# Final sums of two token tiles moved to TensorE, and 52 filler products in place of 16 around the first gather

## The chip, the cores and the metric

The kernel runs on one core of a Trainium2 chip. TensorE (PE) multiplies, VectorE (DVE), ScalarE (ACT) and GpSimd (POOL) do elementwise work, and SyncE (SP) issues most transfers. Each engine works through its own queue in order and waits for others on semaphores. The metric is the device time of one execution in microseconds. TensorE's clock has two levels, 1.2 and 2.4 GHz; the profile shows the granted clock as a share of the full one.

## What is computed

One layer on 512 tokens of width 1024: RMSNorm, an input projection, two mixers (Mamba-2 SSD and HGRN2), an output projection with a residual, then a mixture of 16 experts of which each token uses two, a second residual and a final RMSNorm. What the change touches is this part of the reference, cut:

```python
def hier_moe(h, router_group, router_expert, w_gate, w_up, w_down):
    # g_w: weight of the best of 4 groups; top_w, top_i: the best 2 of its 4 experts
    combine = jnp.sum(jax.nn.one_hot(expert_id, N_EXPERTS, dtype=f32)
                      * (g_w[:, None] * top_w)[..., None], axis=1)
    def expert_step(acc, inp):
        wg, wu, wd, c = inp
        hid = jax.nn.silu(t @ wg) * (t @ wu)
        return acc + c[:, None].astype(t.dtype) * (hid @ wd), None
    ...
    x = x + hier_moe(h, ...)
    return rmsnorm(x, final_norm_w)
```

## The kernel before

All matrices are float32. Where precision matters, a factor is split in a high part (rounded by ScalarE) and a low part (the difference, made by VectorE or GpSimd), and three products are summed; a product of 128x512 of such parts is one instruction. A plain float32 product, as of the fillers, is two.

The front (to about 277 us) is projection, mixers, output projection and router logits. Then the routing is worked out by VectorE in small steps, and TensorE turns its tables into lists: `find_all` gives the list of tokens of each expert (for the gathers), `find_targets` the rows to which each expert's results go (for the scatters). Tokens are handled in 4 tiles of 128 (`TT`), experts in the order 0 to 15, up to 112 tokens each (`CAP`); if one had more, further rounds would run (`later_rounds`: each engine loads the number of rounds and branches over the loop's body, which is not entered here).

For each expert GpSimd gathers its token rows from DRAM (L693), TensorE turns them (`turn_tokens`, L1991), ScalarE and VectorE split them, then come 24 products for gate and up, the turn of the hidden layer and 12 products for down. SyncE loads three blocks of 1 MB of weights per expert; a block's buffer is free when it has been split. ScalarE copies the result from two banks (L1040, L1042), and GpSimd scatters it to `pairs_dram` (L714), whose first 512 rows take each token's first expert and whose last 512 rows its second.

TensorE would idle while the lists are made and while the first gather is under way. `keep_warm(n)` issues n filler products of 128x128 there, whose result nobody reads. In `pe_round` three such groups stand around the first gather: after `find_all`, after `find_targets`, and between the first turn and `first_gate_up_a`.

At the end the final sum of a tile is residual + g1 * first expert + g2 * second expert. The rows of the first term's expert are complete before the last four experts' scatters; residual and first term (`early`) are therefore made by VectorE right behind the expert loop (L1607). When the last scatter has landed, SyncE loads the 4 tiles of the second choices (`late`, L592). For each tile VectorE adds g2 * late + early (`add_late`, L1633), ScalarE sums the squares (L1068) and takes the root (L764), and VectorE scales (`final_norm`, L1639); SyncE stores it (L595). VectorE takes them in the order add 0, add 1, norm 0, add 2, norm 1, add 3, norm 2, norm 3.

What sets the order is the program text of each engine, written out by hand; there is no planner.

## Time and profile before

| | |
|---|---|
| median of 3 runs | 470.52 us (470.41 to 471.61) |
| the profiled execution | 473.07 us |
| its span, first to last instruction | 471.3 us |
| mean granted clock of TensorE | 0.967 |
| busy: TensorE, VectorE, ScalarE, GpSimd | 92%, 73%, 58%, 34% |

The profiled execution is a run of its own, 2.55 us above the median of the others; its span leaves out 1.8 us around the first and last instruction. In the rows, L and a number is a line of the kernel, "x16" a count of instructions, the part in brackets the idle time of the engine just before and what ended it. PE is TensorE's products, PEld its weight loads, and a q behind an engine's name its sequencer or queue. The modelled end of a product includes its drain, so products that start 0.11 us apart show a length of 0.275 us each. A filler shows as two instructions.

### The profile page before, as it was taken

To read this page: it belongs to the slowest core of one execution; us is meant where nothing else is said; L and a number is where in the kernel's file an instruction comes from. 1 tells how busy PE (TensorE), PEld (TensorE's weight loads), DVE (VectorE), ACT (ScalarE), POOL (GpSimd) and SP (SyncE) were. 2 spreads that over 40 slices of the span, in tenths; PEclk is the share of its full clock that TensorE was granted. 3 is DMA by queue.
4 is the path that set the end of the run, shared out by engine and by line. 5 is a ranking of instruction groups with operands and counts; after the bars stand their busy time and mean duration, and the time that the engine had idled before them with its cause. 6 is when DMAs were issued, how large, how long until landed. Compare 5 with 4: busy or idle time off the path is not lost.

```text
span 471.3 us, 7023 instructions
## 1 busy us (share of the span) xinstructions
PE 434.8 (92%) x2707; PEld 380.0 (81%) x2707; DVE 345.0 (73%) x527; ACT 274.1 (58%) x454; POOL 159.9 (34%) x120
## 2 busy tenths in 40 slices
PE   8999999999999899999999987999999999999800
PEld 7678887899998798999999977888888888887600
DVE  4466999756767989899765367577887788767846
ACT  6753555236463172337254344589998999879523
POOL 4660000000013001115200404288878887885210
PEclk9999999999999999999999987999999999999965
DMA  8850224140202134041389412979999999998265
GB/s 306 343 221 31 88 90 136 67 156 6 86 0 91 43 109 147 17 196 72 130 334 359 170 47 73 340 277 369 382 365 349 382 374 370 357 327 321 81 213 203
DMA packets 21055, 94.55 MB, mean 201 GB/s; under 512 B 4844, under 2 KB 7064, under 8 KB 12696
## 3 DMA queue, kind: packets, MB, share of 16 engines
q1 hardware_dynamic: 14280, 83.53, 47.0%
q0 software_dynamic: 4096, 8.41, 5.5%
q10 hardware_dynamic: 2640, 2.11, 1.4%
q8 instruction: 23, 0.38, 0.3%
q14 instruction: 16, 0.13, 0.1%
HBM read 88.79 MB, written 11.54 MB: 213 GB/s over the span
## 4 chain that ended last, share of the span: by engine, by line
PE 58%; DVE 22%; DMA 9%; ACT 7%; issue 3%; POOLq 0%; SPq 0%; DVEq 0%; ACTq 0%
PE bank L1667 31%; DMA arena<-in_w_gate_up_dram 5%; PE bank L2003 4%; PE bank L2005 4%; PE bank L2004 4%; DVE arena L1169 3%; PE bank L1991 2%; PE bank L1743 2%; DVE wl L1090 2%; PE bank L1868 2%; ACT wh L760 1%; DMA pairs_dram<-arena 1%; DVE actl L1549 1%; DMA X<-h_dram,arena 1%; DMA arena<-in_x_first_dram 1%
## 5 line engine op out<-in xcount | busy, mean ns | idle before, releaser
L1667 PE MATMUL bank<-wh,acth 128*128 128x256 f32 x320 | 91.9, 287 | 0.8 <-DVE actl L1084 0.8
L1667 PE MATMUL bank<-wh,actl 128*128 128x256 f32 x320 | 90.5, 283 | 0.0
L1667 PE MATMUL bank<-wl,acth 128*128 128x256 f32 x320 | 90.5, 283 | 0.0
L1667 PEld LDWEIGHTS bank<-wh,acth 128*128 128x128 f32 x320 | 61.2, 191 | 1.1 <-issue 1.0
L625 POOL TENSOR_TENSOR wl<-raw,wh 128x2048 fp32r<-128x2048 f32 x4 | 20.2, 5040 | 121.7 <-ACT wh L760 121.7
L1667 PEld LDWEIGHTS bank<-wl,acth 128*128 128x128 f32 x320 | 61.3, 191 | 0.0
L1667 PEld LDWEIGHTS bank<-wh,actl 128*128 128x128 f32 x320 | 61.2, 191 | 0.0
L704 POOL TENSOR_TENSOR wl<-raw,wh 128x1024 fp32r<-128x1024 f32 x15 | 36.0, 2419 | 44.3 <-ACT wh L955 44.3
L2003 PE MATMUL bank<-wh,acth 128*128 128x512 f32 x124 | 50.1, 404 | 0.6 <-DVE wl L1543 0.4
L2005 PE MATMUL bank<-wh,actl 128*128 128x512 f32 x124 | 48.6, 392 | 0.0
L2004 PE MATMUL bank<-wl,acth 128*128 128x512 f32 x124 | 48.4, 390 | 0.0
L1667 PE MATMUL bank<-acth,wh 128*128 128x512 f32 x112 | 44.2, 395 | 0.9 <-DVE arena L1152 0.6
L1667 PE MATMUL bank<-acth,wl 128*128 128x512 f32 x112 | 43.6, 390 | 0.0
L1667 PE MATMUL bank<-actl,wh 128*128 128x512 f32 x112 | 43.6, 389 | 0.0
L704 POOL TENSOR_TENSOR wl<-arena,wh 128x1024 fp32r<-128x1024 f32 x16 | 38.7, 2440 | 13.4 <-ACT wh L955 13.4
L760 ACT ACTIVATE wh<-raw 128x2048 fp32r<-128x2048 f32 x17 | 32.5, 1911 | 16.0 <-PE bank L1667 11.3
L1549 DVE TENSOR_TENSOR actl<-arena,acth 128x1024 fp32r<-128x1024 f32 x30 | 35.5, 1221 | 2.2 <-ACT acth L969 1.2
L1537 DVE TENSOR_TENSOR actl<-bank,acth 128x512 fp32r<-128x512 f32 x32 | 20.6, 686 | 19.0 <-ACT acth L1007 19.0
L1543 DVE TENSOR_TENSOR wl<-arena,wh 128x1024 fp32r<-128x1024 f32 x20 | 26.8, 1377 | 7.0 <-ACT wh L960 7.0
L1090 DVE TENSOR_TENSOR wl<-raw,wh 128x2048 fp32r<-128x2048 f32 x13 | 29.7, 2286 | 2.4 <-ACT wh L760 2.3
L969 ACT ACTIVATE acth<-arena 128x1024 fp32r<-128x1024 f32 x30 | 30.0, 1052 | 0.0
L693 POOL DMA_INDIRECT X<-h_dram,arena x16 | 26.9, 1679 | 7.4 <-DVE arena L1499 4.7
(364 smaller groups left out, 1019.4 us busy)
## 6 DMA issues: line engine op xcount, KB each, us to landing
arena<-in_w_gate_up_dram SPq DMA_DIRECT2D x18, 1024.0 KB, 15.7
raw<-in_w_units_dram SPq DMA_DIRECT2D x17, 1024.0 KB, 4.8
arena<-in_w_down_dram SPq DMA_DIRECT2D x16, 1024.0 KB, 14.1
raw<-in_w_gate_up_dram SPq DMA_DIRECT2D x14, 1024.0 KB, 15.9
arena<-pairs_dram SPq DMA_DIRECT2D x6, 512.0 KB, 5.6
arena<-in_x_first_dram SPq DMA_DIRECT2D x3, 768.0 KB, 7.9
arena<-in_x_dram SPq DMA_DIRECT2D x4, 512.0 KB, 12.6
arena<-in_x_dram SPq DMA_DIRECT2D x1, 2048.0 KB, 11.1
```

What stands on the lines that cost most here:

```text
L693: gp.indirect_dma_start(hg[j][0:CAP, :], None, h2_dram, bass.IndirectOffsetOnAxis(ap=gix[0:CAP, PERM[e]:PERM[e] + 1], axis=0), bounds_chec ...
L704: gp.tensor_tensor(wl[:, 0, c], raw_a[b][:, c], wh[:, 0, c].bitcast(F32), ALU.subtract).then_inc(wla_ok, 1)
L760: sc.activation(wh[:, u % SPL, :], raw[:, u % RAW, :], ACT.Copy).then_inc(wh_ok, 1)
L969: sc.activation(down_high(e)[:, c], raw_c[e % WSETS][:, c], ACT.Copy).then_inc(whc_ok, 1)
L1090: ve.tensor_tensor(wl[:, u % SPL, :], raw[:, u % RAW, :], wh[:, u % SPL, :].bitcast(F32), ALU.subtract).then_inc(wl_ok, 1)
L1537: ve.tensor_tensor(gtl[b][:, c], bank[2 + h][:, :], gth[b][:, c].bitcast(F32), ALU.subtract).then_inc(gl_ok, 1)
L1543: ve.tensor_tensor(wl[:, 1, c], raw_b[e % WSETS][:, c], wh[:, 1, c].bitcast(F32), ALU.subtract).then_inc(wlb_ok, 1)
L1549: ve.tensor_tensor(down_low(e)[:, c], raw_c[e % WSETS][:, c], down_high(e)[:, c].bitcast(F32), ALU.subtract).then_inc(wlc_ok, 1)
L1667: ins = te.matmul(acc_ap, a, b, start=(j == 0), stop=(j == n - 1))
L2003: te.matmul(bank[b][:, :], ah, uh[:, k, :], start=(first and k == 0), stop=False)
L2004: te.matmul(bank[b][:, :], ah, ul[:, k, :], start=False, stop=False)
L2005: ins = te.matmul(bank[b][:, :], al_, uh[:, k, :], start=False, stop=(last and k == kh - 1))
```

## The change

It does these things:

- The filler groups around the first gather have 18, 26 and 8 products in place of 8, 4 and 4.
- Tiles 2 and 3 of the final sum are no longer added by VectorE. TensorE multiplies the identity with `early` and a diagonal of the gates (`late_diag`, made by ScalarE) with `late`, and sums both in a bank; each tile takes two banks of 512 columns. Ahead of this TensorE has 8 fillers, and 20 more between the two kinds of products.
- For these tiles ScalarE squares each bank as it is ready, passes on the first half's sum with a small step of its own, and adds it as the bias of the root; VectorE scales from the banks into `late`.
- Tile 3 is stored in two halves, each when it is scaled. VectorE's order is add 0, add 1, norm 0, norm 1, norm 2, norm 3.
- Three semaphores at the start of the program are merged into one that counts to 3.

```diff
@@ -284,6 +284,7 @@
         rounds = part(1).bitcast(I32)
 
         early = [raw[:, 1, 0:D], raw[:, 1, D:2 * D], arena[:, 0:D], arena[:, D:2 * D]]
+        late_diag = [gate[:, 0, i * P:(i + 1) * P] for i in range(2)]
         late = [arena[:, a:a + D] for a in range(8 * D, 12 * D, D)]
         assert ofs[0] <= 22528
 
@@ -590,18 +591,22 @@
                 sp.wait_ge(sca_out[j], n * (16 * PER_Y))
             for tt in range(TT):
                 sp.dma_start(late[tt], pairs_dram[T + tt * P:T + (tt + 1) * P, :]).then_inc(row_in[tt], 16)
-            for tt in range(TT):
+            for tt in range(TT - 1):
                 sp.wait_ge(fin_ok, tt + 1)
                 sp.dma_start(out[0, tt * P:(tt + 1) * P, :], late[tt]).then_inc(out_st, 16)
-            sp.wait_ge(out_st, 16 * TT)
+            for h in range(2):
+                c = slice(h * 512, (h + 1) * 512)
+                sp.wait_ge(fin_ok, TT + h)
+                sp.dma_start(out[0, (TT - 1) * P:TT * P, c], late[TT - 1][:, c]).then_inc(out_st, 16)
+            sp.wait_ge(out_st, 16 * (TT + 1))
 
         @block.gpsimd
         def _(pool):
             ch = Chain(pool, pool_step)
             gp = nc.gpsimd
             gp.memset(eps[:, 0:1], EPS)
-            gp.memset(eps[:, 1:2], 4 * EPS).then_inc(eps_ok, 1)
-            gp.memset(ones[:, :], 1.0).then_inc(ones_ok, 1)
+            gp.memset(eps[:, 1:2], 4 * EPS).then_inc(const_ok, 1)
+            gp.memset(ones[:, :], 1.0).then_inc(const_ok, 1)
             gp.memset(ident[:, :], 0.0)
             gp.memset(fold[:, :], 0.0)
             ch.link(gp.memset(upto[:, :], 1.0))
@@ -772,7 +777,7 @@
                     dst = acth[:, :].rearrange("p (k t) -> p k t", k=KD)[:, 4 * half:4 * half + 4, tt * P:(tt + 1) * P]
                     sc.activation(dst, src[:, :].rearrange("p (k t) -> p k t", k=4), ACT.Copy).then_inc(ah_ok, 1)
 
-            act.wait_ge(eps_ok, 1)
+            act.wait_ge(const_ok, 1)
             root(hidh[:, 0:1], eps[:, 0:1], 1.0)
             turned = acth[:, :].rearrange("p (k t) -> p k t", k=KD)
 
@@ -1060,13 +1065,25 @@
             act.sem_inc(y0_ok, 1)
             act.sem_inc(y1_ok, 1)
             act_round(0, 0, True)
-            later_rounds(act, act_round)
-
+            n = later_rounds(act, act_round)
+            act.wait_ge(early_ok, n * TT)
+            for i in range(2):
+                sc.activation(late_diag[i], ident[:, :], ACT.Copy, scale=r1[:, 11, 2 + i:3 + i]).then_inc(diag_in, 1)
             ch.link(sc.activation(dec[:, 0, 0:1], ident[:, 0:1], ACT.Sqrt))
-            for tt in range(TT):
+            for tt in range(2):
                 act.wait_ge(res_ok, tt + 1)
                 ch.link(sc.activation(X[:, tt, :], late[tt], ACT.Square, accum_out=st[:, 0, tt:tt + 1]))
                 root(st[:, 5, tt:tt + 1], st[:, 0, tt:tt + 1], 1.0 / D).then_inc(fsd_ok, 1)
+            for tt in range(2, TT):
+                act.wait_ge(sum_mm, 2 * tt - 3)
+                ch.link(sc.activation(X[:, tt, 0:512], bank[2 * tt - 4][:, :], ACT.Square,
+                                      accum_out=st[:, 0, tt:tt + 1]))
+                sc.activation(st[:, 2, tt:tt + 1], st[:, 0, tt:tt + 1], ACT.Identity, scale=1.0 / D, bias=eps[:, 0:1])
+                act.wait_ge(sum_mm, 2 * tt - 2)
+                ch.link(sc.activation(X[:, tt, 512:1024], bank[2 * tt - 3][:, :], ACT.Square,
+                                      accum_out=st[:, 3, tt:tt + 1]))
+                sc.activation(st[:, 5, tt:tt + 1], st[:, 3, tt:tt + 1], ACT.Sqrt, scale=1.0 / D,
+                              bias=st[:, 2, tt:tt + 1]).then_inc(fsd_ok, 1)
 
         @block.vector
         def _(dve):
@@ -1639,11 +1656,22 @@
                 ve.scalar_tensor_tensor(late[tt], late[tt], st[:, 1, tt:tt + 1], bc[:, :], ALU.mult,
                                         ALU.mult).then_inc(fin_ok, 1)
 
+            def final_norm_halves(tt):
+                dve.wait_ge(fsd_ok, tt + 1)
+                ch.link(ve.reciprocal(st[:, 1, tt:tt + 1], st[:, 5, tt:tt + 1]))
+                for h in range(2):
+                    c = slice(h * 512, (h + 1) * 512)
+                    ins = ve.scalar_tensor_tensor(late[tt][:, c], bank[2 * tt - 4 + h][:, :], st[:, 1, tt:tt + 1],
+                                                  bc[:, c], ALU.mult, ALU.mult)
+                    if h == 1 or tt == TT - 1:
+                        ins.then_inc(fin_ok, 1)
+
             add_late(0)
-            for tt in range(1, TT):
-                add_late(tt)
-                final_norm(tt - 1)
-            final_norm(TT - 1)
+            add_late(1)
+            final_norm(0)
+            final_norm(1)
+            final_norm_halves(2)
+            final_norm_halves(3)
 
         @block.tensor
         def _(pe):
@@ -1656,7 +1684,7 @@
                 for _ in range(n):
                     te.matmul(bank[1][:, 0:P], ones[:, :], upto[:, :], start=True, stop=True)
 
-            pe.wait_ge(ones_ok, 1)
+            pe.wait_ge(const_ok, 2)
             for _ in range(WARM):
                 te.matmul(bank[1][:, 0:P], ones[:, :], ones[:, :], start=True, stop=True)
 
@@ -2073,11 +2101,11 @@
 
             def pe_round(r, base):
                 find_all(r)
+                keep_warm(18)
+                find_targets(r)
+                keep_warm(26)
+                turn_tokens(r, base, 0)
                 keep_warm(8)
-                find_targets(r)
-                keep_warm(4)
-                turn_tokens(r, base, 0)
-                keep_warm(4)
                 first_gate_up_a(r, base)
                 turn_tokens(r, base, 1)
                 gate_up_b(base, 0)
@@ -2085,7 +2113,21 @@
                     pe_expert(r, base, e)
 
             pe_round(0, 0)
-            later_rounds(pe, pe_round)
+            n = later_rounds(pe, pe_round)
+            keep_warm(8)
+            pe.wait_ge(early_ok, n * TT)
+            for tt in range(2, TT):
+                for h in range(2):
+                    te.matmul(bank[2 * tt - 4 + h][:, :], ident[:, :], early[tt][:, h * 512:(h + 1) * 512], start=True,
+                              stop=False)
+            for _ in range(20):
+                te.matmul(bank[7][:, 0:P], ones[:, :], upto[:, :], start=True, stop=True)
+            pe.wait_ge(diag_in, 2)
+            for tt in range(2, TT):
+                pe.wait_ge(row_in[tt], 32)
+                for h in range(2):
+                    te.matmul(bank[2 * tt - 4 + h][:, :], late_diag[tt - 2], late[tt][:, h * 512:(h + 1) * 512],
+                              start=False, stop=True).then_inc(sum_mm, 1)
 
 
 _SENT = ["x", "x_first", "w_units", "w_dt", "conv_w", "conv_b", "dt_bias", "a_log", "d_skip", "ssd_norm_w",
```

Around the first gather TensorE's queue holds this before. `arena,gate` at the first are the lists of `find_all` (L1972) and `find_targets` (L1981), `upto,ones` are fillers, `ident,X` is the turn of the first tokens, `wh,acth` the first products:

```order
L1657 MATMUL bank<-upto,ones 128x128 x6
L1972 MATMUL bank<-arena,gate 128x16 x8
L1657 MATMUL bank<-upto,ones 128x128 x8
L1981 MATMUL bank<-arena,gate 128x16 x8
L1657 MATMUL bank<-upto,ones 128x128 x4
L1991 MATMUL bank<-ident,X 128x128 x8
L1657 MATMUL bank<-upto,ones 128x128 x4
L2030 MATMUL bank<-wh,acth 128x512
```

and this after the change:

```order
L1685 MATMUL bank<-upto,ones 128x128 x6
L2000 MATMUL bank<-arena,gate 128x16 x8
L1685 MATMUL bank<-upto,ones 128x128 x18
L2009 MATMUL bank<-arena,gate 128x16 x8
L1685 MATMUL bank<-upto,ones 128x128 x26
L2019 MATMUL bank<-ident,X 128x128 x8
L1685 MATMUL bank<-upto,ones 128x128 x8
L2058 MATMUL bank<-wh,acth 128x512
```

Nothing but the three counts has changed: the turn stands behind 44 fillers of two instructions each, where it stood behind 12, and the first product behind 8 more in place of 4.

At the end of the program VectorE's queue holds this before. `arena,raw` and `arena` on L1633 are the adds, L1639 the scalings:

```order
L1628 REGISTER_ALU
L1633 SCALAR_TENSOR_TENSOR arena<-arena,raw 128x1024 x2
L1638 RECIPROCAL st<-st 128x1
L1639 SCALAR_TENSOR_TENSOR arena<-arena,st,bc 128x1024
L1633 SCALAR_TENSOR_TENSOR arena<-arena 128x1024
L1638 RECIPROCAL st<-st 128x1
L1639 SCALAR_TENSOR_TENSOR arena<-arena,st,bc 128x1024
L1633 SCALAR_TENSOR_TENSOR arena<-arena 128x1024
L1638 RECIPROCAL st<-st 128x1
L1639 SCALAR_TENSOR_TENSOR arena<-arena,st,bc 128x1024
L1638 RECIPROCAL st<-st 128x1
L1639 SCALAR_TENSOR_TENSOR arena<-arena,st,bc 128x1024
```

and this after, where `bank` marks what is read from the sums of TensorE:

```order
L1645 REGISTER_ALU
L1650 SCALAR_TENSOR_TENSOR arena<-arena,raw 128x1024 x2
L1655 RECIPROCAL st<-st 128x1
L1656 SCALAR_TENSOR_TENSOR arena<-arena,st,bc 128x1024
L1655 RECIPROCAL st<-st 128x1
L1656 SCALAR_TENSOR_TENSOR arena<-arena,st,bc 128x1024
L1661 RECIPROCAL st<-st 128x1
L1664 SCALAR_TENSOR_TENSOR arena<-bank,st,bc 128x512 x2
L1661 RECIPROCAL st<-st 128x1
L1664 SCALAR_TENSOR_TENSOR arena<-bank,st,bc 128x512 x2
```

Two adds are gone, and the scalings of tiles 2 and 3 are two of half the width.

TensorE's queue ended at the branch before (L461 and L460 there). After the change it goes on behind it. `arena,ident` are the early sums, `arena,gate` the late rows with the gates' diagonals:

```order
L1695 MATMUL bank<-wh,turn 128x512
L462 REGISTER_ALU
L462 COMPARE_AND_BRANCH
L461 UNCONDITIONAL_BRANCH
L1685 MATMUL bank<-upto,ones 128x128 x8
L2118 REGISTER_ALU
L2121 MATMUL bank<-arena,ident 128x512 x4
L2124 MATMUL bank<-upto,ones 128x128 x20
L2129 MATMUL bank<-arena,gate 128x512 x4
```

Four f32 products of 128x512 stand ahead of 20 fillers, and four behind them.

## Rows read from the trace of the kernel before

**Rows 1.** The page: granted clock of TensorE in 40 equal slices, in tenths
```profile
PEclk9999999999999999999999987999999999999965
```

**Rows 2.** Timeline, first gather: start, length (us), engine, line, work, idle before
```profile
285.87 2.31 PE L1657 MATMUL bank<-upto,ones 128*128 128x128 f32 x16
...
287.31 1.23 POOL L693 DMA_INDIRECT X<-h_dram,arena  x1 [4.71 <-DVE arena L1499]
...
288.09 0.36 PE L1981 MATMUL bank<-arena,gate 128*128 128x16 f16 x8
...
291.96 1.09 PE L1991 MATMUL bank<-ident,X 128*128 128x128 f32 x8 [2.51 <-DMA X<-h_dram,arena]
...
292.88 1.55 PE L1657 MATMUL bank<-upto,ones 128*128 128x128 f32 x8
...
294.09 0.78 PE L2030 MATMUL bank<-wh,acth 128*128 128x512 f32 x1
...
298.12 1.03 PE L1991 MATMUL bank<-ident,X 128*128 128x128 f32 x8
```

**Rows 3.** Timeline, fillers alone at the full granted clock
```profile
286.67 1.50 PE L1657 MATMUL bank<-upto,ones 128*128 128x128 f32 x12
```

**Rows 4.** By stretch: length, busy PE, PEld, DVE, ACT, POOL, clock, DMA share, GB/s
```profile
294.00:295.00 1.00, 1.00 (x5) 0.90 (x4) 1.00 (x2) 0.00 (x0) 0.00 (x0) 0.50 0.91 336
```

**Rows 5.** Chain that ended last, 284 to 320 us: start, length (us), what
```profile
302.50 0.23 PE bank L2004
```

**Rows 6.** By stretch, PE alone: length, busy (x), clock, DMA share, GB/s
```profile
302.00:393.00 91.00, 90.97 (x447) 1.00 0.94 356
...
428.00:443.00 15.00, 13.66 (x59) 1.00 0.65 246
```

**Rows 7.** Timeline of SyncE: start, length (us) of a DMA issue, line
```profile
306.16 0.43 SPq L531 DMA_DIRECT2D raw<-in_w_gate_up_dram  x1
315.72 0.33 SPq L537 DMA_DIRECT2D arena<-in_w_down_dram  x1
```

**Rows 8.** Loads issued 300 to 310 us: KB each, us to landing
```profile
raw<-in_w_gate_up_dram SPq DMA_DIRECT2D x1, 1024.0 KB, 9.3
```

**Rows 9.** One line, f32 product 128x512: ns min/median/max, first and last start
```profile
L1713 PE MATMUL bank<-gate,ones x2: 590/590/591, 22.9 to 23.3; 128*128 128x512 f32 x2
```

**Rows 10.** Timeline of the end, all engines
```profile
447.47 0.60 ACT L1042 ACTIVATE arena<-bank 128x512 f32<-128x512 f32 x1 [0.78 <-PE bank L1667]
...
452.39 1.28 ACT L1065 ACT_TABLE_LOAD   x1 [4.32 <-issue]
...
453.70 1.75 SPq L592 DMA_DIRECT2D arena<-pairs_dram  x4
457.06 2.48 DVE L1633 SCALAR_TENSOR_TENSOR arena<-arena,raw 128x1024 f32<-128x1024 f32 x2 [6.36 <-DMA arena<-pairs_dram]
458.45 1.06 ACT L1068 ACTIVATE X<-arena 128x1024 f32<-128x1024 f32 x1 [4.56 <-DVE arena L1633]
...
459.63 0.29 ACT L764 ACTIVATE st<-st,eps 128x1 f32<-128x1 f32 x1
459.83 1.04 ACT L1068 ACTIVATE X<-arena 128x1024 f32<-128x1024 f32 x1
...
466.96 1.28 DVE L1639 SCALAR_TENSOR_TENSOR arena<-arena,st,bc 128x1024 f32<-128x1024 f32 x1
```

**Rows 11.** One line: TensorE's branch over the later rounds
```profile
L460 PEldq COMPARE_BRANCH  x1: 3329/3329/3329, 446.2 to 446.2; - x1
```

**Rows 12.** One line, the loads of the late rows
```profile
DMA to landing us min/median/max: 3.2/4.7/6.1
```

**Rows 13.** Groups of ACT by shape, reading a bank: busy us, mean ns
```profile
L1042 ACT ACTIVATE arena<-bank 128x512 f32<-128x512 f32 x16 | 9.5, 596 | 1.3 <-PE bank L1667 1.3
```

**Rows 14.** Groups of DVE by shape, reading a bank: busy us, mean ns
```profile
L1401 DVE TENSOR_TENSOR arena<-bank,arena 128x512 f32<-128x512 f32 x8 | 5.5, 689 | 11.0 <-PE bank L1667 11.0
```

**Rows 15.** One line, the stores of the output
```profile
DMA to landing us min/median/max: 2.7/2.7/2.7
```

6 lines of the change are left out of this document (3 added, 3 removed).

## The prediction

> **What bounds the kernel now.** I read the granted clock of the page first [rows 1]. TensorE is at full speed in nearly every slice, apart from a dip about 60% into the span and the last 20 us. Second, the table of TensorE alone: from 302 to 393 us it is busy 90.97 of 91.00 us, and from 428 to 443 still 13.66 of 15.00 [rows 6]. So from the first expert to the last, TensorE's own work sets the pace. What starts that stage later ends it later by as much, unless idle time goes, and only the last stretch has any: 1.3 us.
>
> Third, the timeline around the first gather [rows 2]. GpSimd issues the gather at 287.31, and TensorE turns its tokens (L1991) at 291.96, after 2.51 us of idle that the landing ended. All fillers ahead of that lie in a wait; those behind the turn lie in the wait for ScalarE to round the turned tokens. Then come 12 products of 128x512, 294.09 to 298.12. The granted clock is 0.50 from 294 to 295 [rows 4], right behind that idle time; at full clock such products start 0.23 us apart [rows 5].
>
> Fourth, the end [rows 10]. The last expert's last half is copied at 447.47, scattered, and read back by four loads from 453.70 on. VectorE and ScalarE then pass four tiles between them: VectorE's add, ScalarE's square and root, VectorE's scaling. TensorE does nothing. VectorE ends at 466.96 + 1.28 = 468.24, and a store lands 2.7 us after its issue [rows 15].
>
> **The fillers around the first gather.** Eight fillers are 16 rows, so one is two instructions. Twelve instructions at full clock take 1.50 us, and one alone 0.275, so they start (1.50 - 0.275)/11 = 0.111 us apart [rows 3], and a filler costs 0.223 us. Before, the three groups have 8, 4 and 4 of them; the first is issued from 285.87 to about 288.0, and find_targets (L1981) starts at 288.09 [rows 2].
> - Group one has 18. Ten more are 20 x 0.111 = 2.2 us, so find_targets runs at 290.2 and, with some 0.25 of its 0.36 us ahead of the next filler, ends at 290.5. VectorE reads its result only after it has split the first two token tiles, so this move costs nothing by itself.
> - Group two has 26: 52 x 0.111 = 5.8 us, to 296.3. Here the cover runs out: the tokens are there at 291.96, so the turn is 296.3 - 291.96 = 4.35 us late.
> - Group three has 8: 16 x 0.111 = 1.78 us, where the same place took 294.09 - 292.88 = 1.21. That is 0.57 more, and ScalarE's first rounding still lies within it.
> - What they buy: no idle ahead of the products, so these run at full clock, 12 x 0.23 = 2.76 us in place of 298.12 - 294.09 = 4.03. That gives 1.27 back.
>
> At the second turn the sum is 4.35 + 0.57 - 1.27 = 3.65, say **3.7 us late**. The bounds: 3.3 if a filler's instructions are only 0.107 us apart, a quarter of the 0.43 that 512 columns take (below), 4.0 if each of the three changes of shape costs another 0.1 us.
>
> The Trainium skill, TensorE: Matmul & The Clock Gate, section "Why this matters for your kernels", advises to leave TensorE no idle gap between bursts, so that its clock doesn't drop. By that rule alone this edit gains the 1.27 us. The trace agrees on the fall; the rule has no price for fillers that outlast the gap.
>
> **Does the delay reach the end?** What the expert stage waits for (splits, loads) is released by TensorE's own progress, so it moves along. The way out would be weights that are late now and would be less so then. But the load issued at 306.2 [rows 7] lands 9.3 us later [rows 8], at 315.5, just ahead of the next issue at 315.7 [rows 7]: the queue is empty there, before and after, and its long busy stretch also starts 3.7 us later. I carry all 3.7; the other bound is 1.3 less.
>
> **The end of the program.** Times here are on the clock of the trace of before; the 3.7 us come on top at the end. Gone from VectorE are two adds of 1.28 us. New on TensorE: 8 fillers, 4 identity products of 128x512, 20 fillers, 4 gate products. New on ScalarE: two 128x128 diagonals, hidden since it waits until 458.45, and four half squares out of the banks with two small steps, in place of two whole squares. New on VectorE: four half scalings out of the banks. The last store is halved. The merged start-up semaphores count the same events: nothing.
> - TensorE leaves its branch at 446.2 + 3.33 = 449.6 [rows 11]. At full clock it needs 8 x 0.223 = 1.8 us, then four f32 products of two instructions 0.43 apart [rows 9], 4 x 0.86 = 3.4, then 20 x 0.223 = 4.5: it is at its last wait at 459.3. It idles from 447.4 to 449.6, about the idle time after which the clock fell at the gather, so I take a fall here too, of some 3 us (the products' 1.27 us above are half of the 2.5 us that they spent in it), which costs half of that: 460.8. The early sums are done at 457.06 - 6.36 = 450.7, where VectorE's last idle begins [rows 10], and tile 2's row is in by then (the loads take 3.2 to 6.1 us [rows 12] from 453.7 to 455.0).
> - The four banks are then done at 461.8, 462.7, 463.5 and 464.4, 0.15 later for their reader.
> - ScalarE: a whole square to its root takes 459.63 - 458.45 = 1.18 us, 0.12 above its own 1.06 [rows 10]; a half out of a bank is 0.60 [rows 13], so 0.72, and 0.20 from a small step's start to the next square (459.83 - 459.63). Tile 2 starts at 461.95 and takes 1.84, tile 3 starts at 463.8, its root at 465.4, ends at 465.7.
> - VectorE: reciprocal and start 0.2, two halves of 0.69 [rows 14], out at 467.3. Before it was 468.24: **0.9 us earlier**. If TensorE keeps its clock, ScalarE is the limit (free at 461.2) and the end is at 466.6, 1.6 earlier. If the branch takes the 4.3 us that ScalarE's did (idle ahead of the table load at 452.39) and the low clock lasts twice as long, TensorE is 2.4 us later and the end is 1.5 after that of before.
> - The last store is 256 KB in place of 512: bounds 0 and 0.7 us (half of some 1.4 us that 512 KB need at the 356 GB/s of rows 6); I take 0.5.
>
> So the end gains 0.9 + 0.5 = **1.4 us**; bounds a gain of 2.3 and a loss of 1.5.
>
> **Sum.** Span 471.3 + 3.7 - 1.4 = 473.6 us; the profiled execution, 473.07 before, would read 475.4. It lies 2.55 us above the median of the runs, 470.52, and I carry the difference: 470.52 + 2.3 = **472.8 us**.
>
> **Rivals.**
> 1. The delay is absorbed. If the last weight loads come earlier against TensorE, the 1.3 us of idle in 428 to 443 vanish: 470.52 + 3.7 - 1.3 - 1.4 = 471.5 us. For it: those waits exist, on VectorE's splits. Against: the empty queue at 315.5. Chance 0.12.
> 2. The new end is late. TensorE stays at half clock from its fall on: 8 fillers, 4 products and 20 fillers take twice 9.7 us, to 469.0, and the four gate products 6.9 more, to 475.9; with ScalarE's 0.72 + 0.3 and VectorE's 1.6 the end is at 478.5, 10 us late, and the time about 484. For it: the clock is low in the last two slices now [rows 1]. Against: fillers raised it before the gather. 0.03. The milder form, the bound of +1.5 above, gives 470.52 + 3.7 + 1.5 - 0.5 = 475.2 us: 0.07.
> 3. Faster: the fillers fit their gap. That needs the first tokens to land at about 296.3 in the runs without a profile, 4.4 us after this trace's landing. Then the head is 0.57 - 1.27 = -0.7, the end -1.4, and the time 468.4 us. The sign turns where the landing is 2.3 us later than here, 294.3. For it: the gather takes 4.6 us from its issue and may differ from run to run. Against: nothing in the trace suggests twice that. 0.05. The skill's rule above would come out here.
>
> My forecast keeps 0.73. A measurement of this kernel tells about 0.3%, 1.4 us, from no change. The forecast's own spread is 471.5 (3.3 and a gain of 2.3) to 474.5 (4.0 and an end that gains nothing); a chance of 0.05 of it lies within 1.4 us. Slower by more than 0.3%: 0.68 + 0.10 + 0.02 of rival 1 = 0.80. Within: 0.05 + 0.10 = 0.15. Faster: 0.05. The range 471.2 to 474.8 leaves out rivals 2 (all but its edge) and 3 and the edges of the rest.
>
> **What would show it.** In the profile after: the first turn at about 296.3 with the gather landed at 291.9, and no idle ahead of it; the clock at 1.00 in the first products, 0.23 apart; the second turn at 301.8; the same pace per expert behind it; the last expert's copy at 451.2; the gate products starting at 464 to 465; VectorE's last half ending some 3 us later than now. I am wrong if the second turn is less than 3 us late, if TensorE's idle in the last experts is gone, or if the gate products wait for nothing and start later than 466.

## The result and the profile after

| | before | after |
|---|---|---|
| median, timed together | 470.70 us (470.41 to 471.61) | 475.72 us (474.95 to 476.55) |
| ratio | | 1.0104 [1.0081, 1.0127] |
| profiled execution, span | 473.07, 471.3 | 475.41, 473.7 |
| mean granted clock | 0.967 | 0.992 |

The change makes the kernel slower, by 5.0 us in this timing. It was timed twice more: 474.23 beside 471.19 (1.0059 [1.0036, 1.0081]) and 475.25 beside 470.90 (1.0078 [1.0049, 1.0107]). The mean of the three ratios is 1.0080, or 3.8 us. I had forecast 2.3 us more, a median of 472.8 and at most 474.8. The span (473.6 forecast) and the profiled execution (475.4) came out almost exactly, and the median did not: that gap is what the runs have to explain. The hit on the span turns out to be luck (see the section on the prediction).

The page of after, its line of the granted clock. The dip about 60% into the span is smaller than in [rows 1], and the last slices stay high:

```profile
PEclk9999999999999999999999989999999999999989
```

The timeline around the first gather in the kernel after (start, length in us, engine, line, work; idle before in brackets), to be held against [rows 2]:

```profile
284.77 4.26 PE L1685 MATMUL bank<-upto,ones 128*128 128x128 f32 x36
286.20 1.23 POOL L698 DMA_INDIRECT X<-h_dram,arena  x1 [4.04 <-DVE arena L1516]
...
289.07 6.05 PE L1685 MATMUL bank<-upto,ones 128*128 128x128 f32 x52
...
294.96 1.04 PE L2019 MATMUL bank<-ident,X 128*128 128x128 f32 x8
295.83 1.95 PE L1685 MATMUL bank<-upto,ones 128*128 128x128 f32 x16
297.54 0.48 PE L2058 MATMUL bank<-wh,acth 128*128 128x512 f32 x1
...
300.40 1.04 PE L2019 MATMUL bank<-ident,X 128*128 128x128 f32 x8
```

The idle time ahead of the first turn (2.51 us in [rows 2]) is gone and the turn stands right behind the fillers: they outlast the gather. In what follows the head is the time from the last product of find_all (285.84 before, 284.74 after) to the second turn: 298.12 - 285.84 = 12.28 us before, 300.40 - 284.74 = 15.66 after.

The same kernel by stretch (length, busy us and count of PE, PEld, DVE, ACT, POOL; granted clock, DMA share, GB/s), for [rows 4, 6]:

```profile
297.60:300.40 2.80, 2.80 (x14) 2.24 (x13) 1.05 (x1) 0.00 (x0) 0.00 (x0) 1.00 0.99 300
302.00:393.00 91.00, 90.88 (x448) 75.42 (x447) 71.98 (x79) 81.96 (x116) 70.10 (x38) 1.00 0.90 342
```

The first expert products run at the full clock, and TensorE is busy all through the experts as before. The end of the kernel after, for [rows 10]:

```profile
452.33 3.08 PE L1685 MATMUL bank<-upto,ones 128*128 128x128 f32 x14 [2.69 <-issue]
...
455.96 1.80 SPq L593 DMA_DIRECT2D arena<-pairs_dram  x4
456.13 3.60 PE L2121 MATMUL bank<-arena,ident 128*128 128x512 f32 x8
...
459.56 4.63 PE L2124 MATMUL bank<-upto,ones 128*128 128x128 f32 x40
...
461.54 2.48 DVE L1650 SCALAR_TENSOR_TENSOR arena<-arena,raw 128x1024 f32<-128x1024 f32 x2 [8.62 <-DMA arena<-pairs_dram]
...
464.10 3.67 PE L2129 MATMUL bank<-arena,gate 128*128 128x512 f32 x8
...
465.68 0.58 ACT L1079 ACTIVATE X<-bank 128x512 f32<-128x512 f32 x1
...
469.61 1.41 DVE L1664 SCALAR_TENSOR_TENSOR arena<-bank,st,bc 128x512 f32<-128x512 f32 x2
470.38 0.99 SPq L600 DMA_DIRECT2D out_dram<-arena  x2
```

VectorE's first late addition starts 461.54 - 455.96 = 5.58 us after SyncE issues the loads of the late rows. Before it was 457.06 - 453.70 = 3.36. From there to the last instruction it takes 12.12 us where it took 14.27. So the new end gains 2.15 us behind the rows, and the rows take 2.22 back: from their issue to the end it is 17.70 us, against 17.63 before. ScalarE goes from the root of tile 1 (465.48) straight to the first bank, so in this trace the late rows hold up the whole chain behind them.

### The profile page after: what moved, and what is told of

Its sections match the earlier page's. It is cut to its first block, busy times and chain, and to the rows that moved or that the text cites. A ratio compares the mean times of both kernels' runs of the same rounds, so it can differ in the third digit from the quotient of the medians.

```text
span 473.7 us, 7323 instructions
## 1 busy us (share of the span) xinstructions
PE 454.4 (96%) x2851; PEld 395.1 (83%) x2851; DVE 343.5 (73%) x527; ACT 275.4 (58%) x462; POOL 159.6 (34%) x120
## 4 chain that ended last, share of the span: by engine, by line
PE 58%; DVE 21%; DMA 8%; ACT 8%; issue 3%; DVEq 0%; SPq 0%; POOLq 0%; ACTq 0%
PE bank L1695 31%; DMA arena<-in_w_gate_up_dram 5%; PE bank L2031 4%; PE bank L2033 4%; PE bank L2032 4%; DVE arena L1186 3%; PE bank L1685 2%; PE bank L2019 2%; DVE wl L1107 2%; PE bank L1896 2%; DMA arena<-in_x_first_dram 1%; ACT wh L765 1%; DMA arena<-pairs_dram 1%; DMA pairs_dram<-arena 1%; DVE actl L1566 1%
## 6 DMA issues: line engine op xcount, KB each, us to landing
arena<-in_w_down_dram SPq DMA_DIRECT2D x16, 1024.0 KB, 12.2
```

## The experiments

All ran on one core like the two kernels, each batch beside the kernel before on one chip. The ratio is to that kernel; it is not exactly the quotient of the two medians.

| run | fillers | end | median us | ratio, 95% interval | head us | rows issued to end us |
|---|---|---|---|---|---|---|
| before | 8, 4, 4 | old | 470.70 | 1 | 12.28 | 17.63 |
| before again | 8, 4, 4 | old | 471.35 | 1.0015 [0.9992, 1.0039] | 12.59 | 17.55 |
| before third | 8, 4, 4 | old | 470.02 (profiled) | | 10.44 | 17.67 |
| fillers only | 18, 26, 8 | old | 475.31 | 1.0108 [1.0066, 1.015] | 15.66 | 17.56 |
| fillers only again | 18, 26, 8 | old | 475.58 | 1.009 [1.0062, 1.0118] | 16.37 | 17.71 |
| 18, 44, 8 | 18, 44, 8 | old | 479.11 | 1.0171 [1.0135, 1.0207] | 19.67 | 17.59 |
| 18, 6, 4 | 18, 6, 4 | old | 470.36 | 1.0011 [0.9991, 1.0032] | 10.38 | 17.56 |
| end only | 8, 4, 4 | new | 470.16 | 0.9979 [0.9953, 1.0005] | 10.45 | 15.95 |
| end only again | 8, 4, 4 | new | 469.99 | 0.9986 [0.9957, 1.0014] | 10.38 | 16.77 |
| end without fillers | 8, 4, 4 | new | 470.68 | 0.9999 [0.997, 1.0027] | 12.22 | 17.76 |
| after | 18, 26, 8 | new | 475.72 | 1.0104 [1.0081, 1.0127] | 15.66 | 17.70 |
| after again | 18, 26, 8 | new | 474.23 | 1.0059 [1.0036, 1.0081] | 15.66 | 16.77 |
| after, five rounds | 18, 26, 8 | new | 475.25 | 1.0078 [1.0049, 1.0107] | 15.80 | 16.93 |
| both, 18, 6, 4 | 18, 6, 4 | new | 469.15 | 0.9974 [0.995, 0.9997] | 10.81 | 16.52 |
| the same again | 18, 6, 4 | new | 469.95 | 0.9966 [0.9942, 0.9991] | 11.14 | 16.25 |
| 15 end fillers | 18, 6, 4 | new | 469.18 | 0.9973 [0.9952, 0.9993] | 10.75 | 16.57 |
| 10 end fillers | 18, 6, 4 | new | 470.19 | 0.9983 [0.9961, 1.0006] | 10.56 | 16.30 |
| end only, code shifted | 8, 4, 4 | new | 485.00 | 1.0303 [1.0262, 1.0343] | 10.57 | 16.68 |
| after, code shifted | 18, 26, 8 | new | 485.45 | 1.0334 [1.0298, 1.037] | 15.96 | 16.35 |
| after, shifted with bf16 | 18, 26, 8 | new | 475.71 | 1.0087 [1.0054, 1.012] | 18.39 | 16.53 |

The median of the kernel before beside them was 470.85 us for the first "before again", "fillers only", "end only" and "end without fillers"; 470.40 for "18, 6, 4", the first "both, 18, 6, 4" and the two code shifts; 471.19 for "18, 44, 8", "after again" and the bf16 shift; 470.90 for "after, five rounds" and the other three repeats; 470.99 for the last two of fewer end fillers.

**Either half alone.** Three kernels, and the kernel before once more. Fillers only, on the kernel before:

```diff
                 find_all(r)
-                keep_warm(8)
+                keep_warm(18)
                 find_targets(r)
-                keep_warm(4)
+                keep_warm(26)
                 turn_tokens(r, base, 0)
-                keep_warm(4)
+                keep_warm(8)
```

> Before with the filler groups 18, 26 and 8 alone. Theory A (fillers outlast the wait for the first gather, and the expert stage passes the whole delay on): 3.7 us slower than before, the first turn some 4 us behind the landing. Theory B (part of the measured 5 us is absorbed or is not from here): under 2 us slower.

End only is the kernel after with 8, 4 and 4; the third kernel is that one without its end fillers:

```diff
-            keep_warm(8)
             pe.wait_ge(early_ok, n * TT)
...
-            for _ in range(20):
-                te.matmul(bank[7][:, 0:P], ones[:, :], upto[:, :], start=True, stop=True)
             pe.wait_ge(diag_in, 2)
```

> After with the filler groups back at 8, 4 and 4: the new end alone. Theory A (the sum on TensorE gains what I had worked out): 1.4 us faster than before. Theory B (the first late row landed 5.6 us after its issue where it was 3.4 before, because TensorE's instruction fetch of 16 KB runs through one of the same DMA engines): between 0 and 1.5 us slower than before, and the trace shows a packet of 16 KB on the instruction queue during the load of the late rows.

> The new end alone, with its 8 and 20 filler products left out, so that TensorE has 112 instructions less behind the branch. Theory B of the run before (the fetch): no 16 KB packet meets the late rows, these land 3.4 us after their issue again, and the time is 1 to 2 us below the end with fillers, although the four gate products may run at half clock. Theory C (the slow landing is chance or comes from the scatters): rows land as with fillers, and the time is the same or up to 1 us above, since the products are at half clock.

> The kernel before, unchanged. Its profiled execution was 2.5 us above the median of its other runs, that of the kernel after was not. Theory A (the clock dips around the routing differ from run to run): a new trace shows fewer or shorter dips before the first gather and a span of about 468.7 us, and find_all earlier by about 1 us. Theory B (the profile itself costs 2.5 us here): the span is 471.3 us again. Timed: equal to before within 0.3%.

Fillers only is 4.5 us above the kernel before of its batch, more than the 3.65 of the sum, and as slow as both parts together. The end alone gains 0.7 us, half of the 1.4 of the sum, with an interval that just includes no gain. So each term was off, in the same direction. The trace of end only has a piece of TensorE's code among the late rows, as theory B expected; the time above before that it also expected did not come. Without its fillers the end gains nothing on the median, where the theory of the code fetch expected it 1 to 2 us below the end with fillers. The timeline without them shows why:

```profile
448.20 5.40 PE L2120 MATMUL bank<-arena,ident 128*128 128x512 f32 x8 [3.34 <-DVE arena L1624]
458.18 5.37 PE L2126 MATMUL bank<-arena,gate 128*128 128x512 f32 x8 [4.58 <-DMA arena<-pairs_dram]
```

Behind 4.58 us of idle the eight gate instructions take 5.37 us, mostly at half clock; in the kernel after they take 3.67. From the issue of the rows to the end it is 17.76 us, against 15.95 and 16.77 in the two traces with fillers. In the traces the end fillers are worth their place; on the median (470.68 against 470.16 us) the difference is within the noise.

**Fillers that fit the gather.** The second group ends when the tokens land if it has about 6 in place of 26. With the new end and with the old one:

```diff
                 find_targets(r)
-                keep_warm(26)
+                keep_warm(6)
                 turn_tokens(r, base, 0)
-                keep_warm(8)
+                keep_warm(4)
```

> The changed end stays; the filler groups are 18, 6 and 4 in place of 18, 26 and 8. If the price of the fillers is only that they outlast the gather (theory A), the second group now ends about 5.9 us after the last find_all product, which is when the rows land in the kernel before (4.4 to 5.0 us after an issue at 1.46), and turn2 comes 10.4 to 10.8 us after find_all, in place of 15.7 with 52 fillers and 12.2 to 12.6 in the dipping runs with 16. The granted clock should stay at 1.0 between the gather and the first expert products. The end should again take 12.1 us from the first late addition to the last write, against 14.3. Span about 467.5, median about 468.3, ratio about 0.995. If the fillers as such cost (theory B: their instructions and the weight loads behind them, whether they wait on the gather or not), turn2 comes at 13 us or later and the median is above 470.

> The kernel before with the filler groups 18, 6 and 4 in place of 8, 4 and 4 and no other edit. Theory A: turn2 10.4 to 10.8 us after find_all against 12.3 to 12.6, no half clock at the first products, so 1.5 us less up to there; whether it arrives at the end depends on late weights, which moved the expert stage by up to 2.5 us between the runs so far. Median 469 to 470.5, ratio 0.996 to 1.0. Theory B: slower than before, 471 or more.

The timeline of both, 18, 6, 4, around the gather:

```profile
285.61 4.77 PE L1685 MATMUL bank<-upto,ones 128*128 128x128 f32 x36
290.22 0.35 PE L2009 MATMUL bank<-arena,gate 128*128 128x16 f16 x8
290.42 1.58 PE L1685 MATMUL bank<-upto,ones 128*128 128x128 f32 x12
291.84 1.04 PE L2019 MATMUL bank<-ident,X 128*128 128x128 f32 x8
...
296.39 1.03 PE L2019 MATMUL bank<-ident,X 128*128 128x128 f32 x8
```

Again there is no idle ahead of the turn, but the turn comes 6.26 us after find_all and not 10.22. The head is 10.81, and both parts together are now faster than the kernel before: 0.9974, with an interval just below 1. That is less than I had expected (468.3 us, 0.995), but theory A holds: the price of the fillers is what outlasts the gather. With the old end the head is as short in the trace (10.38), but the median shows no gain at all, 1.0011. This is a miss of the expectation (0.996 to 1.0) that the section on the prediction comes back to.

**More of the same.** One more step up, 18 products more in group two:

```diff
-                keep_warm(26)
+                keep_warm(44)
```

> The kernel before with filler groups of 18, 44 and 8, that is 18 products more in the second group than the run with the changed kernel's fillers alone (475.3). Each took 0.213 us, so turn2 should come 3.84 us later, 19.5 us after find_all. If delay at the head is carried whole through the expert stage (my step), the median is 479.1 to 479.2. If the expert stage takes up part of a delay (rival 1), 477 to 478.5.

Its timeline has 88 instructions in the second group, and fillers only has 52 in 6.05 us:

```profile
289.68 10.07 PE L1657 MATMUL bank<-upto,ones 128*128 128x128 f32 x88
299.58 1.04 PE L1991 MATMUL bank<-ident,X 128*128 128x128 f32 x8
```

The head is 19.67 us, 4.01 more, so a filler costs 0.223. The median is 7.9 above before, against 4.5 for fillers only: 3.5 of the 4.0 arrive (3.0 or 3.8 by the ratios to the two timings of fillers only), within the intervals all of it. The delay is carried through the expert stage.

**How the executions of before differ.** A third trace of the kernel before, and later the two halves and the whole once more in one batch:

> The kernel before, word for word, for one more trace. The two so far ran at half clock in the first expert products and their profiled executions took 473.1 and 473.3, against a median of 470.5 to 471.4. If the half clock at that place comes in some executions and not in others, a trace without it shows the second turn 10.4 to 10.8 us after find_all in place of 12.3 to 12.6, and a profiled time near 471.5. If it comes in all, 12.3 to 12.6 again and about 473.

> The changed kernel once more, word for word. If the fetch of TensorE's instructions amid the late rows belongs to the kernel (theory C), a third 16 KB fetch again starts 8 to 10 us behind the branch and the first late addition comes 5 to 5.6 us after the rows are issued; span about 473.7. If it was chance (rival D), 3.3 us and a span near 471.5. The median is that of before plus 4.5 to 5.3 either way, since it was 475.7 in four runs.

> The changed kernel, timed beside the three below and the kernel before on one chip. If the two timings of it so far (ratios 1.0104 and 1.0059) are two draws of one size, the ratio is 1.007 to 1.009. By the parts: 3.1 to 3.4 us for the fillers against an execution of the kernel before that runs its first expert products at half clock and 5.2 against one that does not, less 2.15 at the end, plus 0.5 to 2.3 for the late rows: 3.0 to 5.0 above before when the executions of before are about half of each kind. The trace should again have a fetch of 16 KB amid the late rows and a first late addition 3.8 us or more after the issue.

> The changed end with fillers in groups of 18, 6 and 4, once more. If its gain is real (theory A), the ratio is again 0.994 to 0.999 and the median 0.5 to 1.5 us below that of tail only and 4 to 6 below the changed kernel: the difference to the changed kernel is 24 products of 0.213 us, 5.1, plus the delay of the late rows where that occurs. The trace again without half clock at the first expert products, second turn 10.4 to 10.9 us after find_all.

> The changed end with the 16 fillers of the kernel before, once more. By the parts 2.15 us less at the end, less 0.5 for the late rows: ratio 0.995 to 0.998. If the gain at the end does not reach the median (as 0.9979 with an interval up to 1.0005 left open), 0.999 to 1.001.

> The kernel before with the 52 fillers of the change and no other edit, once more. 3.1 to 3.4 us against an execution of before with half clock at the first products, 5.2 against one without: ratio 1.008 to 1.011. Then the changed kernel of the same batch should lie 2.15 us below it less the delay of its late rows (0.5 to 2.3): 0 to 1.6 us below.

The third trace of before, timeline of the gather, and its first products by stretch (columns as above):

```profile
288.12 1.14 PE L1657 MATMUL bank<-upto,ones 128*128 128x128 f32 x8
291.34 1.09 PE L1991 MATMUL bank<-ident,X 128*128 128x128 f32 x8 [2.08 <-DMA X<-h_dram,arena]
292.27 1.06 PE L1657 MATMUL bank<-upto,ones 128*128 128x128 f32 x8
295.92 1.04 PE L1991 MATMUL bank<-ident,X 128*128 128x128 f32 x8
```

```profile
293.10:294.10 1.00, 1.00 (x8) 0.83 (x7) 1.00 (x3) 0.02 (x1) 0.00 (x0) 1.00 0.94 307
```

The idle time is there, 2.08 us, and yet the clock is 1.00 in the products: the head takes 10.44 us, not 12.28, and the execution 470.02 us, not 473.07. Of seven traces with 8, 4 and 4 fillers (these three, the three with the new end, and one below) three ran their first products at half clock (12.2 to 12.6 us) and four did not (10.4 to 10.6). The idle time ahead of the turn was 2.41, 2.51 and 2.86 us in the three, and 2.08, 2.20, 2.21 and 2.37 us in the four. So in all seven the fall goes with the longer idle time, but the nearest two are 0.04 us apart, and nothing here set the length on purpose: that it alone decides is not shown. What is shown is that one kernel has executions of both kinds.

The batch of four gives the sum by medians: fillers only +4.7, end only -0.9, both +4.35, and both with fillers that fit -0.95 us. The parts add up, within their intervals. The last two kernels differ by 5.3 us, and by 24 fillers of 0.223 us, 5.35. Two forecasts of this group missed: after again is only 3.0 us above before (4.5 to 5.3 expected), and its first late addition comes at 3.87 us (5 to 5.6 expected).

**The late rows.** Why did they come 2.2 us late? The trace of after has a transfer of TensorE's own instructions among them. Transfers 455.9 to 461.9 us by queue (packets, MB, share of 16 engines), and the loads' time from issue to landing:

```profile
q1 hardware_dynamic: 443, 1.65, 77.5%
q8 instruction: 1, 0.02, 1.8%
```

```profile
DMA to landing us min/median/max: 5.5/6.8/7.9
```

Fillers only, in the same place, has no row of queue 8, and:

```profile
DMA to landing us min/median/max: 3.2/5.2/7.0
```

The instructions arrive in pieces of 16 KB, 25 of them in the trace of after, for 5702 products and weight loads; my expectations below take one for 256 instructions. The 36 more fillers are 144 instructions, since each is two products and two weight loads: they may have moved a piece onto the rows (theory C). Two kernels shift the code by more products at the very start, where TensorE waits. End only, with 144 instructions more, and after, with 112 more to make 256 (`WARM` 38 there):

```diff
-    WARM = 10
+    WARM = 46
...
-                te.matmul(bank[1][:, 0:P], ones[:, :], ones[:, :], start=True, stop=True)
+                te.matmul(bank[1][:, 0:1], ones[:, :], ones[:, 0:1], start=True, stop=True)
```

> The changed end with 8, 4 and 4 fillers (as in the run tail only), and 36 products more at the very start of the program, where TensorE waits: the 10 warm-up products of 128 columns become 46 of one column. These are 144 TensorE instructions more, as the fillers of the changed kernel bring, so the code of the end lies as it does in the changed kernel. Theory C (the fetch of TensorE's instructions delays the late rows): a 16 KB transfer of TensorE's instructions starts about 1.6 us after the late rows are issued, and VectorE's first late addition comes 5 to 5.6 us after the issue in place of 3.8 without the shift. Rival D (the delay of the changed kernel was chance or came from the traffic of the weights): no change, 3.3 to 3.8 us.

> The changed kernel with 28 products more at the very start (the 10 warm-up products of 128 columns become 38 of one column), 112 TensorE instructions more, which with its 144 make 256, the distance of two fetches: the code of the end lies as in the run tail only. Theory C: no fetch in the 4 us behind the issue of the late rows, first late addition 3.3 to 3.8 us after the issue instead of 5.6, so 1.8 to 2.3 us less at the end: span about 471.7, median about 473.4, ratio about 1.006 in place of 1.010. Rival D: 5.6 us again or anything, time as the changed kernel, 475.5.

Both cost far more at the start than I had thought. The timeline of the first:

```profile
1.12 19.79 PE L1689 MATMUL bank<-ones 128*128 128x1 f32 x92 [1.12 <-POOL ones L609]
```

One column is no cheaper here than 128: 19.79 / 92 = 0.215 us an instruction, where in after 20 instructions of 128 columns take 4.58 us at this place, 0.229 each. The medians, 485.00 and 485.45, say nothing on the end therefore; the rows do. They came 3.29 and 3.41 us after their issue, without a piece of code among them in either. That is what theory C expects of the second, and not of the first, where it expected 5 to 5.6. Rival D expects what the first shows. I repeated the second with cheap instructions:

```diff
-            for _ in range(WARM):
-                te.matmul(bank[1][:, 0:P], ones[:, :], ones[:, :], start=True, stop=True)
+            onesh = ones[:, :].bitcast(BF16)
+            for _ in range(76):
+                te.matmul(bank[1][:, 0:16], onesh[:, 0:P], onesh[:, 0:16], start=True, stop=True)
```

> The changed kernel with the 10 warm-up products of 128x128 in f32 at the very start made 76 products of 16 columns in bf16, on the bytes of the same tile: 112 TensorE instructions more in front of everything, in about the same 4.6 us (from 8 products of 16 columns in f16 in 0.41 us). This repeats the run after code shifted without its 10 us at the start. Theory C: no fetch amid the late rows, first late addition 3.3 to 3.4 us after the issue, so 2.1 us less than the changed kernel: span 471.5, median 473.3 to 473.8. Rival D: as the changed kernel.

Again no piece of code among the rows, and the first addition 3.34 us after their issue. But the median is 475.71, over a wide spread (473.87 to 479.08), and the profiled execution, 479.08, spent most of the first filler group at half clock:

```profile
286.35 7.00 PE L1685 MATMUL bank<-upto,ones 128*128 128x128 f32 x36
```

So the time shows no gain from the shift; I had expected 473.3 to 473.8. It is no clean test either: the cheap instructions end after 2.19 us where the old ones took 4.58, TensorE's next twelve products of 128x512 run at about half their later pace (1.91 to 2.07 us for four, then 1.07), and find_all ends at 286.3 us in place of 284.6 to 285.5. Over all traces the late addition and the piece of code go together: a piece of code falls among the rows in the five traces of after (three) and end only (two), and the first addition comes 5.58, 3.87, 4.76, 3.83 and 3.98 us after the issue; in the other traces there is none, and it is 3.27 to 3.43. That the piece causes the delay is likely and not shown: no run moved it at will. Nor does it always lengthen the end: end only has one, and its 15.95 us from issue to end are the shortest of all. None of its four loads took more than 5.6 us, where the slowest took 6.1 to 7.3 in the traces without a piece. In after again the first addition comes at 3.87, but ScalarE waits 0.67 us for the first bank, and the gate products stand right behind TensorE's fillers, so there TensorE and not the rows sets the end. What decides where a piece falls stays open, since the count of instructions alone gave a wrong forecast once.

**What limits the new end.** Both with 18, 6, 4 and fewer end fillers:

```diff
-            for _ in range(20):
+            for _ in range(15):
```

> The changed end with 15 in place of 20 fillers between the identity and the gate products, and 18, 6 and 4 around the gather. In the runs with 18, 6 and 4 the rows came 3.3 us after their issue, the gate products began right behind the fillers, and ScalarE waited 0.97 us for the first bank. If the fillers are what is late there (theory E), 5 fewer start the gate products up to 1.1 us earlier; ScalarE's wait of 0.97 goes and the end comes up to 0.9 us sooner after the issue of the rows: 15.3 to 16 in place of 16.25 to 16.5. Median about 468.9, ratio 0.995 to 0.997. If the row of tile 2 is late anyway (rival F), no change, 16.2 to 16.6, ratio 0.9965 to 0.998.

> The same with 10. Theory E: the fillers end 2.2 us earlier than with 20, ahead of the row of tile 2, so TensorE idles for about 1 us before the gate products; if that does not lower its clock, the end is as with 15. Without any end fillers the clock fell and the gate products came late, 17.8 us from issue to end. Rival F: as with 20 fillers, or worse where the clock falls, 17 to 17.8.

The end of the run with 15, then with 10:

```profile
453.68 3.51 PE L2124 MATMUL bank<-upto,ones 128*128 128x128 f32 x30
458.11 3.67 PE L2129 MATMUL bank<-arena,gate 128*128 128x512 f32 x8 [0.92 <-DMA arena<-pairs_dram]
```

```profile
454.29 2.40 PE L2124 MATMUL bank<-upto,ones 128*128 128x128 f32 x20
458.16 3.67 PE L2129 MATMUL bank<-arena,gate 128*128 128x512 f32 x8 [1.48 <-DMA arena<-pairs_dram]
```

The fillers end earlier and the gate products start no sooner: 7.4 and 7.2 us after the first load's issue, as with 20 (7.4 and 7.1). They wait for the row of tile 2. Rival F was right: fewer fillers gain nothing, since the new end is then bound by the rows' landing, and 16.2 to 16.6 us from issue to end is what it gives.

## Why the prediction was wrong

The direction and the mechanism were right; the size was 2.3 us against 5.0, or 3.8 over three timings, and the range held one of the three medians only. Two terms of the sum were mis-sized. The fillers around the gather cost 4.6 us and not 3.65, since the 1.27 us given back at the first products are mostly absent from the medians; and the end gained 0.5 to 0.9 and not 1.4. Together that is 1.5 to 1.9 us, the miss of the mean of three timings (1.5); what is left of the 2.7 us missed in the first timing lies within its interval (3.8 to 6.0 us above before). Point by point:

- **What bounds the kernel.** Right. TensorE is busy 90.88 of 91.00 us after, and the head's delay is carried: 18 more fillers, 4.0 us, arrive as 3.5.
- **The turn 4.35 us late.** It was 10.22 - 6.12 = 4.10, the third group gave 2.58 - 2.13 = 0.45 (forecast 0.57) and the products 4.03 - 2.86 = 1.17 back (1.27). The sum is 3.38 against 3.65, inside the bounds of 3.3 to 4.0. Held against one trace of before, each term is good to 0.3 us. These are right as differences of two executions, which is not what the medians compare.
- **"That gives 1.27 back" is the step that failed.** The credit was priced on an execution at half clock, as if all were so. Where the clock did not fall, the head is 10.4 us and the fillers cost 5.2. Over the seven traces the mean head is 11.28, which makes the cost 4.4; the medians of fillers only say 4.5 and 4.7. The run 18, 6, 4 with the old end has the bound of the credit: it has the cover without the overrun, and the interval leaves it at most 0.4 us of gain. So the term was 4.6 and not 3.65. Why its median shows less than the share of traces at half clock would give (0.9 us) is open; the expert stage alone differs by up to 3 us between traces (147.0 to 150.0), so a part of a microsecond is hard to find behind it.
- **"I carry the difference" is the same mistake a second time.** The profiled execution of before lay 2.55 us above its median. The third trace of before is 3.05 us faster than the first, and 1.58 of that is the half clock (6.16 against 4.58 us from the first turn to the second); 1.14 more lie in the expert stage. After has no such fall, and its profiled execution lies at its median (475.41 to 475.72). A sum made on one execution has to ask which of its rows the other executions share.
- **The span was hit by luck.** It grew by 2.33 us where the sum had 2.25, but from other parts: the head by 3.38, the last two stretches by 0.05 and 0.07 where the sum had -1.4, the expert stage by -0.07, and the part up to find_all by -1.10. The sum has nothing for the last of these, and the change does not touch that part. The granted clock was 0.50 from 280 to 285.9 us in before and 0.79 from 280 to 284.8 in after; the last product of find_all comes at 284.6 to 285.8 in the traces whose start-up was not edited, with both kernels at either end. So a chance of 1.1 us stood in for the missing gain of the end.
- **"So the end gains 0.9 + 0.5 = 1.4 us"** is the second term that failed. Alone the end gained 0.7 and 0.9 on the median. In the seven traces with end fillers and without a piece of code among the rows it takes 16.25 to 16.68 us from their issue against 17.55 to 17.71, so 1.15. There the sum is nearly right: it has the gate products 460.8 - 453.7 = 7.1 us behind the issue, and they start after 7.1 to 7.6; sooner is not to be had, since with 15 fillers TensorE waits for tile 2's row. The three traces of after have 17.70, 16.77 and 16.93, a gain of 0.5 in the mean, with VectorE's first addition 0.5 to 2.2 us later. The sum took the rows to land as they do before. TensorE's clock fell at the branch as I took it to, for 3 us, and the gate products started at 464.10, where I had 464 to 465; but the fall is not in every execution either, since in end only the same 16 instructions took 2.05 us.
- **Rival 1, the delay absorbed.** Fillers only does have a shorter expert stage, 147.4 and 147.6 us from the second turn to the last product, against 148.9, 149.8 and 147.8 in before. After has 148.84, 148.82 and 148.70. The traces of one kernel differ by as much, so neither absorbing nor losing a microsecond there can be called shown for single traces. Most of the difference is one pair of instructions on VectorE, shown at the end of this document.
- **Rival 2, a late new end** did not come true, in its milder form either: from the issue of the rows the end took 0.07 us more than before in the first trace of after, and less in the other two. **Rival 3** needed tokens at 294.3 or later, 8.5 us after find_all; where the turn waited for them they came after 5.8 to 6.5.
- The Trainium skill, TensorE: Matmul & The Clock Gate, section "Why this matters for your kernels", advises against idle gaps between bursts. The traces agree that with the gap covered the first products always ran at full clock, and the medians show no gain from it alone.

## What to carry to other kernels

Size a filler group to the wait that it covers, in the trace, and count every microsecond beyond it as lost at once: here 20 products too many in one group and 4 in the next cost 5.3 us on the median, where covering the gap well gained at most 0.4. Before an effect of the clock is given a price, look at more than one execution, and don't carry the distance between one profiled execution and the median over to a kernel that removes what made that distance. The version with 18, 6 and 4 fillers and the new end is the fastest here, 0.3% below the kernel before in two timings (0.9974 and 0.9966), small but outside both intervals.

## What had not been expected of the hardware

- An f32 product of 128x1 took 0.215 us an instruction at the start of the program, no less than one of 128x128 there (0.229).
- TensorE's instructions come in pieces of 16 KB through the DMA engines that carry the data. Among late loads of 512 KB such a piece went with a first landing of 3.7 to 5.5 us in place of 3.1 to 3.3, in five traces against fifteen without.
- VectorE's subtraction of the low part, two inputs in SBUF, slows down beside GpSimd's. After, two of them late in the expert stage, and GpSimd's pair:

```profile
432.46 5.06 POOL L709 TENSOR_TENSOR wl<-arena,wh 128x1024 fp32r<-128x1024 f32 x2 [1.07 <-ACT wh L960]
436.01 3.72 DVE L1560 TENSOR_TENSOR wl<-raw,wh 128x1024 fp32r<-128x1024 f32 x2 [0.21 <-ACT wh L965]
439.88 0.47 PE L2031 MATMUL bank<-wh,acth 128*128 128x512 f32 x1 [0.44 <-DVE wl L1560]
```

and in fillers only:

```profile
431.18 5.00 POOL L704 TENSOR_TENSOR wl<-arena,wh 128x1024 fp32r<-128x1024 f32 x2 [1.14 <-ACT wh L955]
436.00 2.39 DVE L1543 TENSOR_TENSOR wl<-raw,wh 128x1024 fp32r<-128x1024 f32 x2 [1.09 <-ACT wh L960]
```

and before:

```profile
430.27 5.04 POOL L704 TENSOR_TENSOR wl<-arena,wh 128x1024 fp32r<-128x1024 f32 x2 [1.09 <-ACT wh L955]
433.81 3.72 DVE L1543 TENSOR_TENSOR wl<-raw,wh 128x1024 fp32r<-128x1024 f32 x2 [0.20 <-ACT wh L960]
```

GpSimd is busy 1.5 us into VectorE's pair in after and in before, and 0.2 us in fillers only; VectorE needs 3.72, 3.72 and 2.39 us. All 20 traces fall in line: 2.36 to 2.56 us where GpSimd's pair reaches at most 0.35 us into VectorE's (five traces), 2.79 to 3.24 where it reaches 0.58 to 1.03 (four), and 3.67 to 3.82 where it reaches 1.47 to 1.60 (eleven). The first nine have expert stages of 147.0 to 148.2 us, the eleven 148.5 to 150.0, and TensorE waits for the pair in after (0.44 us). All three traces of after and two of the three of before are among the eleven, both of fillers only among the nine: and six of the nine have the new end. So this differs between executions of one kernel, and nothing here shows the 1.2 us between after and fillers only to be a cost of the change. What moves GpSimd there was not tried. The Trainium skill, GPSIMD Engine Reference, "Specifications", states that GpSimd shares its SBUF interfaces with VectorE, with contention for instructions of VectorE that have two SBUF inputs; the rows agree.
